# Down-projection weights of a mixture of experts: own landing buffers, an earlier load, and a skipped load for a repeated expert

**Trace summary.** How to read it: one execution, slowest core, us unless ns; L and a number is a source line. 1 busy time by engine, 2 the same in 40 slices (tenths; PEclk the granted TensorE clock), 3 DMA queues, 4 the chain that set the end, 5 groups by cost and what they waited for, 6 DMA issues and landing times. The chain is left out here.

```text
span 1488.5 us, 21478 instructions
## 1 busy us (share of the span) xinstructions
PE 1314.4 (88%) x7164; PEld 1133.4 (76%) x7164; DVE 961.6 (65%) x1156; ACT 848.3 (57%) x1142; POOL 425.8 (29%) x458
## 2 busy tenths in 40 slices
PE   4879898989889898889955999999999999999995
PEld 3869887878778787678844777887778787777874
DVE  3346667364553625634357888888888888887882
ACT  4357576354553624512121777777777778677772
POOL 2410143253453621001001223234333232333321
PEclk9979999999999999899976999999999999999997
DMA  6210101020202102052143799999996998899792
GB/s 179 65 51 1 43 1 43 1 57 1 57 6 56 32 2 114 1 198 85 70 156 130 279 359 343 349 373 355 346 355 234 385 356 312 311 353 353 254 341 76
DMA packets 84116, 263.58 MB, mean 177 GB/s; under 512 B 14421, under 2 KB 39253, under 8 KB 67677
## 3 DMA queue, kind: packets, MB, share of 16 engines
q1 hardware_dynamic: 72684, 241.85, 43.7%
q0 software_dynamic: 10224, 16.81, 4.7%
q10 hardware_dynamic: 1152, 4.19, 0.7%
HBM read 273.26 MB, written 26.77 MB: 202 GB/s over the span
## 5 line engine op out<-in xcount | busy, mean ns | idle before, releaser
L1563 DVE TENSOR_TENSOR unit_lo_w<-arena,unit_hi_w 128x2048 fp32r<-128x2048 f32 x210 | 478.6, 2289 | 108.4 <-ACT unit_hi_w L1158 107.8
L1158 ACT CAST unit_hi_w<-arena 128x2048 fp32r<-128x2048 f32 x210 | 400.3, 1912 | 131.8 <-DMA arena<-in_expert_w_gate_dram 82.5
L588 PE MATMUL psum<-unit_hi_w,xT_hi 128*128 128x512 f32 x560 | 225.3, 402 | 31.9 <-DVE xT_lo L1650 29.3
L588 PE MATMUL psum<-unit_hi_w,xT_lo 128*128 128x512 f32 x560 | 221.7, 396 | 0.0
L588 PE MATMUL psum<-unit_lo_w,xT_hi 128*128 128x512 f32 x560 | 221.6, 396 | 0.0
L588 PE MATMUL psum<-w_hi_r,aT_hi 128*128 128x384 f32 x512 | 179.3, 350 | 16.4 <-DVE w_lo_r L402 10.1
L588 PE MATMUL psum<-w_hi_r,aT_lo 128*128 128x384 f32 x512 | 173.3, 338 | 0.0
L588 PE MATMUL psum<-w_lo_r,aT_hi 128*128 128x384 f32 x512 | 173.3, 338 | 0.0
L710 PE MATMUL psum<-arena 128*128 128x128 f32 x816 | 120.6, 295 | 39.7 <-ACT arena L979 38.1
L1330 DVE CUSTOM_DVE_ANT_0 arena<-psum,arena 128x640 f32<-128x640 f32 (+7 forms) x96 | 66.9, 721 | 133.5 <-PE psum L679 128.9
L588 PEld LDWEIGHTS psum<-unit_hi_w,xT_hi 128*128 128x128 f32 x560 | 107.3, 192 | 59.6 <-issue 37.8
(11 more groups left out here) (215 smaller groups left out, 2326.5 us busy)
## 6 DMA issues: line engine op xcount, KB each, us to landing
arena<-in_expert_w_up_dram SPq DMA_DIRECT2D x72, 1024.0 KB
arena<-in_expert_w_gate_dram SPq DMA_DIRECT2D x72, 1024.0 KB
arena<-in_expert_w_down_dram SPq DMA_DIRECT2D x70, 1024.0 KB, 7.0
arena<-in_w_in_dram SPq DMA_DIRECT2D x17, 512.0 KB, 5.2
arena<-in_x_dram SPq DMA_DIRECT2D x8, 512.0 KB, 6.5
w_out_in<-in_w_out_dram SPq DMA_DIRECT2D x1, 4096.0 KB
arena<-in_x_dram SPq DMA_DIRECT2D x2, 2048.0 KB, 11.0
out_dram<-arena SPq DMA_DIRECT2D x8, 512.0 KB, 2.6
```

Of the source, the lines that this page charges most:

```text
L588: last = pe.matmul(out, lhs, rhs, start=start and n == 0, stop=stop and n == 3 * len(pairs) - 1)
L1158: act.copy(unit_hi_w[u][:, :, :], unit_in[u]).then_inc(unit_hi, 1)
L1563: dve.tensor_tensor(unit_lo_w[u][:, :, :], unit_in[u], unit_hi_w[u][:, :, :].bitcast(F32), ALU.subtract) \
```

**Starting point.**

| | before |
|---|---|
| median of 3 | 1492.26 us (1491.35 to 1500.61) |
| profiled execution, its own time | 1490.25 us |
| its span | 1488.5 us |
| PE busy | 1314.4 us, 88% |
| DVE busy | 961.6 us, 65% |
| ACT busy | 848.3 us, 57% |
| down loads | x70, 1024 KB each, 7.0 us from issue to landing |
| HBM read | 273.26 MB |

**Computes.**

```python
# top 2 experts of one group for each token; tokens sorted by expert, padded to blocks of 128
def expert_block(args):
    toks, gts, e = args
    xb = xt[toks]                                            # 128 x 1024
    hid = jax.nn.silu(xb @ w_gate[e]) * (xb @ w_up[e])       # 1024 x 512 each
    y = hid @ w_down[e]                                      # 512 x 1024
    return y * gts[:, None].astype(y.dtype)
out = jnp.zeros((n_tok, d), y.dtype).at[row_tok].add(y)
```

**Patch.** The landing buffers of units 4 and 5 move from `unit_lo_w` to two places of their own, in the space where the rows of `h2` were. Their first load therefore waits until `h2` has been stored and read. From then on the load of units 4 and 5 waits for VectorE's remainder of the same unit one block earlier (`unit_lo`), not for TensorE's use of it. Gate and up loads were already left out for a repeated expert (`cond=fresh`); now the down loads of blocks 2 and on are too. ScalarE, which writes `unit_hi_w` of units 4 and 5, waits for TensorE's use of it in its own right.

```diff
-        unit_in = [part(24576 + u * 2048 if u < 4 else u * 4096, KE, BANK) for u in range(UNITS)]
+        unit_in = [part(24576 + u * 2048 + (4096 if u >= 4 else 0), KE, BANK) for u in range(UNITS)]
...
-            for u in (0, 1, 4, 5):
+            for u in (0, 1):
+                load_unit(u, 0)
+            sp.wait_ge(h_stored, 16 * T)
+            sp.wait_ge(c_f, T)
+            for u in (4, 5):
                 load_unit(u, 0)
...
-            with sp.Fori(2, last_b + 1) as b:
+            e = sp.value_load(be_i[0:1, 2:3], min_val=0, max_val=NE - 1)
+            fresh = sp.value_load(fresh_i[0:1, 2:3], min_val=0, max_val=1)
+            for u in range(4):
+                sp.wait_ge(unit_lo, UNITS + (u + 1))
+                load_unit(u, e, fresh)
+            e = sp.value_load(be_i[0:1, 1:2], min_val=0, max_val=NE - 1)
+            for u in (4, 5):
+                sp.wait_ge(unit_lo, UNITS + (u + 1))
+                load_unit(u, e)
+            with sp.Fori(3, last_b + 1) as b:
                 for u in range(UNITS):
...
-                    if u < 4:
-                        wait_alone(sp, unit_lo, b * UNITS + (u + 1 - UNITS))
-                        load_unit(u, e, fresh)
-                    else:
-                        wait_alone(sp, unit_used, b * UNITS + (u + 1 - UNITS))
-                        load_unit(u, e)
+                        at = bass.ds(b if u == 0 else b - 1, 1)
+                        e = sp.value_load(be_i[0:1, at], min_val=0, max_val=NE - 1)
+                        fresh = sp.value_load(fresh_i[0:1, at], min_val=0, max_val=1)
+
+                    wait_alone(sp, unit_lo, b * UNITS + (u + 1 - UNITS))
+                    load_unit(u, e, fresh)
             e = sp.value_load(be_i[0:1, bass.ds(last_b, 1)], min_val=0, max_val=NE - 1)
+            fresh = sp.value_load(fresh_i[0:1, bass.ds(last_b, 1)], min_val=0, max_val=1)
             for u in (4, 5):
-                wait_alone(sp, unit_used, last_b * UNITS + (u + 1))
-                load_unit(u, e)
+                wait_alone(sp, unit_lo, last_b * UNITS + (u + 1))
+                load_unit(u, e, fresh)
...
@@ ScalarE, pass_of(b)
-                high_unit(4, b + 1)
-                high_unit(5, b + 1)
+                high_unit(4, b + 1, None if first else b * UNITS + (UNITS - 1))
+                high_unit(5, b + 1, None if first else b * UNITS + UNITS)
...
@@ ScalarE, after the last pass
-                high_unit(u, last_b + 1)
+                high_unit(u, last_b + 1, last_b * UNITS + (u + 1))
```

More of the change, by code:

```diff
@@ L541, in _ @@
                 load_unit(u, e, fresh)
-            with sp.Fori(2, last_b + 1) as b:
+            e = sp.value_load(be_i[0:1, 2:3], min_val=0, max_val=NE - 1)
[8 more added lines that the diff above has]
+            with sp.Fori(3, last_b + 1) as b:
                 for u in range(UNITS):
                     if u in (0, 4):
-                        e = sp.value_load(be_i[0:1, bass.ds(b if u == 0 else b - 1, 1)], min_val=0, max_val=NE - 1)
-                    if u == 0:
-                        fresh = sp.value_load(fresh_i[0:1, bass.ds(b, 1)], min_val=0, max_val=1)
-                    if u < 4:
-                        wait_alone(sp, unit_lo, b * UNITS + (u + 1 - UNITS))
-                        load_unit(u, e, fresh)
-                    else:
-                        wait_alone(sp, unit_used, b * UNITS + (u + 1 - UNITS))
-                        load_unit(u, e)
+                        at = bass.ds(b if u == 0 else b - 1, 1)
[3 more added lines that the diff above has]
+                    load_unit(u, e, fresh)
             e = sp.value_load(be_i[0:1, bass.ds(last_b, 1)], min_val=0, max_val=NE - 1)
+            fresh = sp.value_load(fresh_i[0:1, bass.ds(last_b, 1)], min_val=0, max_val=1)
             for u in (4, 5):
-                wait_alone(sp, unit_used, last_b * UNITS + (u + 1))
-                load_unit(u, e)
+                wait_alone(sp, unit_lo, last_b * UNITS + (u + 1))
+                load_unit(u, e, fresh)
             wait_alone(sp, y_stored, last_b * 16 + 16)
```

**After the run.** New time over old: 0.9728, so faster.

| | before | after |
|---|---|---|
| median of 4 | 1491.8 us (1486.0 to 1500.61) | 1449.75 us (1447.83 to 1452.43) |
| ratio | 1 | 0.9728, 95% interval 0.969 to 0.9766 |
| span of the profiled execution | 1488.5 us | 1446.1 us |
| PE busy | 1314.4 us, 88% | 1296.7 us, 90% |
| weight queue q1 | 241.85 MB | 235.56 MB |

What follows compares the result with a forecast made beforehand. TensorE, held up by late weights in the expert blocks, was taken as closest to its limit; 1492 less 15 us from the passes and 4 us at the end gave 1473 us, range 1460 to 1486.

Steps and rivals of the forecast that it cites:

- What bounds the blocks: Expert blocks: TensorE is closest to its limit but waits about 0.94 us for late weights in each of 33 passes.
- I take half of the 31 us: Expert blocks: 15 us of TensorE's 31 us of waiting come back, since transfers set the pace at DMA share 0.98.
- The share of 0.87 in another stretch: Expert blocks: DMA engines run dry, then get a burst; share 0.87 in one stretch, 0.98 in another.
- The 17 us of the three skipped down loads: Repeated experts: three blocks' down loads dropped, 6.3 MB, 17 us of transfer at 361 GB/s.
- SyncE's wait: SyncE's queue: 386.7 us waiting for TensorE before down loads makes weights late; the change takes this wait away.
- The end: Last down load, 5.01 us on the chain, lands earlier; rounding and remainder stay behind TensorE's last use; 4 us gained.
- The later first load: First load of units 4 and 5 comes later but lies under the routing and costs about nothing.
- The slower side: Early down loads delay gate loads and row gathers; TensorE waits 0.3 us more per pass; about 1498 us; chance 0.05.

**Why the prediction was too small.**

The change made the kernel 42 us faster (1491.8 to 1449.75 us, ratio 0.9728); 19 us were forecast, with a range of 1460 to 1486 us. The main cause is that the loads of the down weights no longer wait for TensorE: with this wait alone put back, and the new buffers and the skip kept, the kernel took 1490.82 us, as long as before.

**What bounds the blocks: right, but mis-sized.** The prediction saw TensorE held up by late weights, priced it at 0.94 us in each of 33 passes, 31 us, and called that the most that the steady part can give. It took 17.95 us for a pass without a wait, but that pass stood right behind a wait: its 48 products of gate and up took 11.17 us, those of the next pass 10.92. A pass with nothing of a wait takes 17.69 us in the kernel after, so that 18.88 - 17.69 = 1.19 us a pass, 39 us, was there to be had. The passes now take 17.75 us on average and give 37.3 us. TensorE's clock is part of this sum, and the prediction had no term for it: in four passes of before TensorE was granted 1.2 in place of 2.4 GHz for part of the pass, after waits of 2.10 to 3.11 us, and the 48 products took 12.60 to 12.80 us where passes with shorter waits took about 11.2. Some 1.5 us each, about 6 us in all, is an estimate from these rows. In the passes of the kernel after this doesn't occur.

**The step that failed: "I take half of the 31 us".** The prediction gave back only 15 of the 31 us: where the DMA share was already 0.98, at 361 GB/s, it took the transfers to set the pace. They didn't. In the kernel after, TensorE is busy 100.00 of 100 us from 1000 to 1100 us while the same engines move 375 GB/s. A share near 1 did not mean that no more could be moved. The page of the kernel before shows it too: two of its slices of 37 us in the expert blocks have 373 and 385 GB/s, so that 361 was no ceiling. The rate followed the length of the pass: 6.29 MB of weights in 18.54 us are 339 GB/s, in 17.69 us 356 (an estimate; gathers and scatters come on top). The Trainium skill says in its HBM Reference, section "Specifications (TRN2)", that a core that streams alone gets about 425 GB/s, well above its 358 GB/s share with both cores at work. This trace agrees as far as it goes: 375 GB/s on the one core in use.

The share of 0.87 in another stretch of before, from 1100 to 1200 us, was misread as well, as a sign of DMA engines that run dry: the kernel after has 0.89 and 322 GB/s there, with TensorE busy 99.91 of 100 us, and with the three skipped down loads put back it has 0.92 and 345 GB/s. The block of a repeated expert lies in this stretch, and its gate and up loads are left out in both kernels.

**The 17 us of the three skipped down loads: worth nothing.** The prediction named this saving as a reason. With the early loads kept and the skip taken out, the kernel took 1448.73 us, no different from the kernel after, so that the DMA engines had room for the 6.3 MB. With late loads the skip gave nothing either (1490.82 us with it, 1489.72 without).

**SyncE's wait: the right cause, in the wrong part.** The prediction read the 386.7 us of SyncE's queue waiting for TensorE as a drained and then flooded DMA, which would put the blame on all six loads. With the down loads early and the gate and up loads held as before, the kernel took 1460.46 us: of the 42 us, 31 come with the down loads' time of issue, and 11 more once gate and up loads stand behind no wait for TensorE. With gate and up loads free and the down loads issued last, by ScalarE's queue, it took 1719.84 us, far slower than before. So the down weights come first. What free gate and up loads alone would give isn't shown, for in both runs that freed gate loads of the wait for TensorE the down loads landed later than before.

The waits say how the loss travels. In the kernel after, from 1000 to 1100 us, VectorE is busy 88.35 and ScalarE 78.50 of 100 us; in a pass of 17.69 us that leaves 2.1 and 3.8 us. Both work in a fixed order, and the down units stand early in it, right behind the hidden rows. A down load that the kernel before issued at 1100.55 us, 15.1 us into a pass, was still on its way when the next pass began at 1104.44; ScalarE stood ready and waited for it until 1107.94. Between 860 and 1400 us ScalarE waited 74.5 us for gate and 41.8 us for down weights, 4.1 us in each of some 29 passes and more than it has left. With the down loads early and gate loads held it was 63.8 and 10.0 us, 2.4 us a pass, and most of TensorE's wait was gone (6.6 us, 24.1 before). In the kernel after, with the down loads issued 8.2 us into the pass, the waits are 24.4 and 0.7 us, and TensorE's is 0.6. TensorE's wait is for `xT_lo`, which VectorE makes behind the remainders of the weights. The figures per pass are estimates from these rows; that the loss travels this way is read from the waits, and no run gave ScalarE or VectorE more room to prove it separately.

**The end: 4 us forecast, 1.4 us came.** The last down weights are there early, but they can only be rounded once TensorE has used those before: the last block's down products still begin 23.2 us after its gate and up products, 24.2 us before. They take 7.60 us instead of the 5.46 us of a pass because TensorE's clock falls once more: it had stood idle 5.54 us, and the granted clock was 0.74 from 1427 to 1435 us. The prediction named the limit by TensorE's last use and still priced too much.

**The later first load: right, it costs nothing.** The passes even began 3.7 us sooner in the profiled execution. Of this, 2.7 us are there when the first expert product starts (799.92 and 802.58 us), ahead of which attention and routing lie; nothing ascribes them to the change, and the four runs of before spread over 14.6 us.

**The slower side** (early down loads slow down gate loads and row gathers) shows next to no cost. The gate loads on the chain took 13.5 to 13.7 us to land in the kernel after, between 886 and 955 us, and 7.9 to 11.7 us in the kernel before, but they were issued early enough: ScalarE's wait for gate weights fell from 74.5 to 24.4 us. Moving the gate loads ahead of the down loads in the kernel before, which made the down loads later, took 1607.55 us: what is dear is delay of the weights needed first.

**What to carry to other kernels.**

Ask of each load what its issue waits for, and what in the consumer's fixed order stands behind its landing. Here a load waited for the last use of the data, when it could wait for an earlier reader of its landing buffer, and that one wait was worth 41 us (1490.82 and 1449.75 us). Look for the room of each engine in a pass, and compare with it the sum of the engine's waits: waits that fit into the room cost little (2.4 us a pass in ScalarE's 3.8 us cost 11 us in all, 4.1 us cost 42). The load that the chain names is the one that landed last; it need not be the one to move. Issue the load that is needed first first; a second queue for it didn't help with the others in flight before it (1719.84 us). Don't halve an expected gain because the DMA share is near 1; look at whether the GB/s beside it have been surpassed in another slice of the same kernel.

**What the runs showed of the hardware.**

A DMA share of 0.98 went with 361 GB/s (before), 1.01 with 375 GB/s (after) and 1.00 with 377 GB/s (early loads, no skip), over 100 us each, with the same 1 MB loads.

TensorE's products for one pass of gate and up took 10.92 us without a wait, 11.17 to 11.19 us after a wait of 0.54 to 0.79 us, and 12.60 to 12.80 us after one of 2.10 to 3.11 us, when the granted clock of the stretch of 20 us that holds them was 0.91 or 0.92.

Down loads issued from ScalarE's queue, behind gate loads issued from SyncE's, took 9.5 us in the median to land, 7.0 us where SyncE issued them ahead of the gate loads. The Trainium skill, "Trainium Kernel Development and Optimization", section "Key Constraints", says that transfers from the different issuing engines run on the same 16 DMA engines and interleave, so that a second issuer saves issue time alone; these two medians and the 15.85 us on that run's chain agree with it.
